# Light expert blocks spread over more heavy ones, and the add-back of gathered rows moved later, in a two-layer trunk with a mixture of experts

**Profiler page.** How to read it: one execution, slowest core, us unless ns; L and a number is a source line. 1 busy time by engine, 2 the same in 40 slices (tenths; PEclk the granted TensorE clock), 3 DMA queues, 4 the chain that set the end, 5 groups by cost and what they waited for, 6 DMA issues and landing times.

```text
span 1515.0 us, 22445 instructions
## 1 busy us (share of the span) xinstructions
PE 1476.6 (97%) x9550; PEld 1133.6 (75%) x9550; DVE 911.1 (60%) x665; ACT 734.3 (48%) x588; POOL 302.9 (20%) x295
## 2 busy tenths in 40 slices
PE   9999999999999999999999999999999999999997
PEld 8887889999998878886666666667666666666785
DVE  6555665655556866885555546555555555555686
ACT  5444455344336435774444445444444544444565
POOL 5599324500024401880000000000000000000100
PEclk9999999999999999999999999999999999999999
DMA  9645538765531164999999999999999999999993
GB/s 346 190 161 173 172 134 299 276 232 190 182 129 42 47 259 150 374 392 407 394 410 403 398 409 413 411 408 408 407 401 397 410 402 409 407 394 407 409 396 150
DMA packets 141597, 469.61 MB, mean 310 GB/s; under 512 B 8648, under 2 KB 21152, under 8 KB 129200
## 3 DMA queue, kind: packets, MB, share of 16 engines
q1 hardware_dynamic: 137424, 454.58, 78.3%
q0 software_dynamic: 3920, 13.44, 2.7%
q10 hardware_dynamic: 144, 0.07, 0.0%
HBM read 462.02 MB, written 15.21 MB: 315 GB/s over the span
## 4 chain that ended last, share of the span: by engine, by line
PE 73%; DMA 14%; DVE 6%; ACT 4%; issue 1%; POOL 1%; POOLq 0%; SPq 0%; ACTq 0%; DVEq 0%
PE PS L2066 70%; DMA weights_raw<-in_moe_w_up 8%; DVE weights_lo L1560 4%; DMA weights_raw<-in_moe_w_gate 4%; ACT weights_hi L1132 3%; PE PS L2281 1%; DMA row_back<-results_by_slot,pair_index 1%; DMA weights_raw<-in_moe_w_down 1%; POOL b_padded L950 1%; PE PS L2480 1%; ACT c_padded L1132 0%; DMA results_by_slot<-small_expert_rows 0%; DVE residual L1560 0%; DMA constants<-in_constants 0%; DVE residual L1955 0%
## 5 line engine op out<-in xcount | busy, mean ns | idle before, releaser
L1560 DVE TENSOR_TENSOR weights_lo<-weights_raw,weights_hi 128x2048 fp32r<-128x2048 f32 (+2 forms) x323 | 680.2, 2117 | 406.4 <-ACT weights_hi L1132 405.3
L1132 ACT ACTIVATE weights_hi<-weights_raw 128x2048 fp32r<-128x2048 f32 (+2 forms) x323 | 564.7, 1754 | 465.2 <-PE PS L2066 311.2
L2066 PE MATMUL PS<-weights_hi,gathered_hi 128*128 128x512 f32 (+1 forms) x640 | 240.2, 375 | 1.6 <-DVE weights_lo L1560 1.0
L2066 PE MATMUL PS<-weights_hi,gathered_lo 128*128 128x512 f32 (+1 forms) x640 | 234.5, 366 | 0.0
L2066 PE MATMUL PS<-weights_lo,gathered_hi 128*128 128x512 f32 (+1 forms) x640 | 234.2, 366 | 0.0
L2066 PE MATMUL PS<-weights_hi,act_transposed_hi 128*128 128x512 f32 x456 | 185.9, 408 | 2.3 <-DVE weights_lo L1560 2.3
L2066 PE MATMUL PS<-x_transposed_hi,weights_hi 128*128 128x256 f32 x640 | 181.2, 283 | 1.3 <-DVE weights_lo L1560 1.1
L2066 PE MATMUL PS<-weights_hi,act_transposed_lo 128*128 128x512 f32 x456 | 180.6, 396 | 0.0
L2066 PE MATMUL PS<-weights_lo,act_transposed_hi 128*128 128x512 f32 x456 | 180.0, 395 | 0.0
L2066 PE MATMUL PS<-x_transposed_hi,weights_lo 128*128 128x256 f32 x640 | 179.6, 281 | 0.0
L2066 PE MATMUL PS<-x_transposed_lo,weights_hi 128*128 128x256 f32 x640 | 179.6, 281 | 0.0
(11 more groups left out here) (330 smaller groups left out, 1453.4 us busy)
## 6 DMA issues: line engine op xcount, KB each, us to landing
weights_raw<-in_moe_w_up SPq DMA_DIRECT2D x127, 896.0 KB, 9.7
weights_raw<-in_moe_w_gate SPq DMA_DIRECT2D x125, 896.0 KB, 9.6
weights_raw<-in_moe_w_down SPq DMA_DIRECT2D x96, 1024.0 KB, 8.3
weights_raw<-in_ret_w_in SPq DMA_DIRECT2D x24, 1024.0 KB, 6.6
weights_raw<-in_moe_w_down SPq DMA_DIRECT2D x32, 512.0 KB, 9.0
weights_raw<-in_ffn_w_gate SPq DMA_DIRECT2D x14, 1024.0 KB, 5.1
weights_raw<-in_ffn_w_up SPq DMA_DIRECT2D x14, 1024.0 KB, 5.1
weights_raw<-in_ffn_w_down SPq DMA_DIRECT2D x14, 1024.0 KB, 4.9
```

Source lines behind the costliest of these rows:

```text
L1132: return nc.scalar.activation(o, i, ACT.Copy)
L1560: return nc.vector.tensor_tensor(o, a, b, op)
L2066: return nc.tensor.matmul(o, l, r, start=start, stop=stop)
```

**Timings so far.**

- median of three runs: 1515.26 us
- the profiled execution, its span: 1516.86 us, 1515.0 us
- TensorE busy / VectorE / ScalarE: 97% / 60% / 48%
- moved by DMA, mean: 469.6 MB, 310 GB/s
- TensorE waited for weight DMAs, 600 to 1515 us: 11.8 (up) + 6.4 (gate) + 0.7 (down) us in 31 waits
- TensorE waited for `weights_lo`, same stretch: 3.2 us in 6 waits
- `slot_rows` loads (one expert's token rows, 512 KB): x7, 7.7 us median from issue to landing
- TensorE on the last light block: ends at 1422.4 us
- TensorE on one heavy gate or up unit: 2.4 us

**Task.**

```python
def _moe(h, router, w_gate, w_up, w_down):      # 8 experts, D = 1024, F = 3584, float32
    logits = xf @ router
    top_logits, top_idx = lax.top_k(logits, 2)
    gates = jax.nn.softmax(top_logits, axis=-1)
    ...
    # each token row xb goes to its two experts e:
    y = (silu(xb @ w_gate[e]) * (xb @ w_up[e])) @ w_down[e]
    ...
    return jax.ops.segment_sum(y * slot_gate, slot_tok)
# h = h + moe; the output is rmsnorm(h) with norm_final
```

**Modification.** A light stage now takes eight heavy blocks instead of seven and eight in turn, so the last light block follows heavy block 110 instead of 104 (of 0 to 119). The four `add_back` steps of VectorE move from units 30, 33, 36 and 39 of the last heavy expert to its units 36, 38, 40 and 42. The order of the weight loads follows from the same function.

```diff
@@ small_positions
     for stage in range(len(LIGHT) * ESTEPS):
         for at in range(6):
             after[k] = 6 * stage + at
-            k += 2 if at == 3 else 1
-        k += stage % 2
+            k += 2 if at in (3, 5) else 1
     return after
@@ VectorE, first_pass
-                        if q == LAST and i in (30, 33, 36, 39):
-                            add_back(0, (i - 30) // 6, (i - 30) // 3 % 2)
+                        if q == LAST and i in (36, 38, 40, 42):
+                            add_back(0, (i - 36) // 4, (i - 36) // 2 % 2)
```

**After the run.** The edit cost 1.4% of the run time.

The changed kernel takes 1537.52 us (median of four runs, 1535.99 to 1537.75) against 1516.08 us before: a ratio of 1.0137, 95% interval 1.0118 to 1.0156. It is 21 us slower. The forecast was 1522 us, 8 in 10 between 1512 and 1529 us, and the measured time lies above that range. The profiled execution took 1537.39 us and has a span of 1535.6 us.

What follows compares the result with a forecast made beforehand. The weight stream was taken to set the pace from 600 to 1450 us, the light rows' late return the tail: landing at 1479 us plus 48 us, less some 5 us, gives 1522 us, 8 in 10 between 1512 and 1529 us.

Steps and rivals of the forecast that it cites:

- VectorE is held by the gathered rows, and TensorE starves: Tail: after only four splits VectorE arrives near 1463 us and stands about 15 us for rows landing about 1479 us.
- The reserve of split units: Tail, during VectorE's stand: TensorE has less than three split units, about 7 us, in hand.
- The wait for the slot rows is "mostly covered by the stream": Light expert 2's turn, ahead of the next heavy expert's: TensorE may stand 4 to 5 us, mostly covered by the stream.
- The last light block is late by 27 us: Before the tail: six more heavy blocks, 11 MB at about 405 GB/s, come ahead of the last light block: 27 us.
- The gathers land sooner, since the loads stop: Tail: loads stopping on a full ring let gathers land sooner; part of some 5 us taken off.
- VectorE catches up faster than the pace before: Tail after the landing: VectorE catches up faster than TensorE's pace; part of some 5 us off, beside 48 us for twelve units.
- the 5 us taken off: Tail: some 5 us off 1527 us, for gathers landing sooner and VectorE catching up faster than TensorE's pace.
- Spreading the light blocks gains about 4 us: 600 to 1450 us and heavy-only tail: spreading removes part of TensorE's weight waits and lag, 4 us, at most 10.

**Why the prediction was wrong in size and right in direction.**

The main cause of the slowdown of 21 us is a pair of waits made by the new places of the light blocks: VectorE stands 12.4 us for the gathered rows, ahead of its splits for TensorE, and TensorE stands 5.4 us for the slot rows (an expert's token rows, loaded into one buffer and turned by matmuls), while the weight stream stops. With the add-backs alone moved later, behind the landing of the rows, the kernel took 1524.35 us (13.2 us less than the changed one), with the two neighbouring turns of slot rows alone set apart 1530.11 us (7.4 us less), and with both 1517.31 us, 0.9999 (0.9989 to 1.0009) of the time before. Nothing is left to be explained beyond the interval, some 1.5 us either way.

Point by point:

- **VectorE is held by the gathered rows, and TensorE starves: right.** Forecast were about 15 us of hold after four splits; the trace has 12.4 us after four splits, and TensorE then waited 12.4 us for a split unit (it began 3.5 us later and ended 3.5 us later). The edit that removes only this hold gave 13.2 us. The reserve of split units lasted 3.5 us, not the 7 us forecast (VectorE's last split ended at 1472.8 us, TensorE stood from 1476.3 us), and the add and the split that followed the landing (3.3 us) used it up.
- **The wait for the slot rows is "mostly covered by the stream": wrong, and the main step that failed.** The prediction saw the wait of TensorE for a second expert's token rows, loaded into the same buffer (4 to 5 us; it was 5.4), and priced it near zero, as if the stream ran on meanwhile. The stream stopped instead: the copy of the turned rows stands ahead of the next split in ScalarE's program, ScalarE idled 11.5 us, VectorE 10.2 us, and SyncE waited 12.4 us for a split before it could issue the next load. TensorE had just two split units left to use when it went on, so one of the three places of the split ring was free by this count; what was missing was the split. From 930 to 950 us 2.97 MB were missing, 7.3 us of stream, and the time was not made up: 7.4 us by the run that took the wait away. No run puts the copy behind the next split, so how much of the 7.4 us hangs on that order is open.
- **The last light block is late by 27 us: mis-sized.** It was late by 37.4 us. Some 6 to 8 us are the stop of the stream above: with that stop taken away, the lag was 31.2 us (the turn of activations behind the last light block starts at 1453.6 instead of 1422.4 us), and 29.0 us with both edits. These two kernels do not differ up to there, so their 2.2 us are what two executions differ by. The 27 us came from the bytes alone; six heavy blocks are also TensorE's time, 12 units of 2.4 us or 28.8 us.
- **The gathers land sooner, since the loads stop: right.** 25.4 us behind the last light block instead of 29.5.
- **VectorE catches up faster than the pace before: wrong.** 50.4 us passed from the landing to the end, where 48 were forecast. At 1490 us TensorE ran at half clock (below), and VectorE's catching up did not show. The whole sum, with measured terms: 1422.4 + 37.4 + 25.4 + 50.4 = 1535.6 us, the span; forecast were 1422.4 + 27 + 29.5 + 48 - 5 = 1522 us. That sum gives a span too, and the time of an execution is 1.8 us longer, which the forecast left out.
- **The slot rows are not the whole miss.** With the two turns set apart the kernel still took 1530.1 us, 8 us above the forecast and just above its range. The terms of that profiled execution are 31.2 us for the light block (27 forecast), 25.4 us to the landing (29.5), 50.6 us to the end (48), nothing of the 5 us taken off beyond the sooner landing, and 1.8 us from span to time.
- **Spreading the light blocks gains about 4 us: wrong.** The 4 us stand in no term of the sum. With both waits mended the spreading gained nothing. TensorE's waits for weights fell by 3.1 us, and its waits for split units rose by 4.0 us. The stream ended at the same time as before, between 1485 and 1490 us: it is made of the same bytes and had hardly stopped in either kernel. The adds packed among the last splits can account for only 1.3 us of the 4.0, the part behind 1422 us, where VectorE was busy for 4.93 of 5 us at 1490 us; the other 2.7 us lie ahead of it, where no add stands. Their cause is open, and no run tried the adds at other places with the waits gone.

**What to carry to other kernels.**

An instruction in an in-order engine that waits for a far-off result has to be placed by the time at which the result lands, not by a count of loop steps: when the producer moves by twelve units and the consumer by six, the engine stands for about the difference (12.4 us here, for six units of 2.4 us), and whatever it feeds stands with it. After a change of an interleaving, list every single buffer that two streams share and look for two uses that have become neighbours. In a stretch that the weight stream bounds, a short stand of TensorE costs what the stream stops for, and this may be more than the stand itself (7.4 against 5.4 us here); look at which engine frees the ring's places, and at what it waits for in its own program. Moving work about in such a stretch can gain no more than TensorE's waits for weights; here they fell by 3.1 us, and none of it reached the time.

**What the runs showed of the hardware.**

Half clock after a stand: the changed kernel's TensorE stood 12.4 us, and the granted clock, 1.00 before it, was 0.50 from 1485 to 1490 us and 0.60 to 1495 us, that is the 1.2 GHz level and then back to 2.4 GHz. The stretches (busy time of TensorE, its weight loads, VectorE, ScalarE and GpSimd; granted clock, DMA share, GB/s) and then its matmuls, after:

```profile
1485.00:1490.00 5.00, 1.28 (x3) 1.12 (x4) 4.73 (x3) 0.00 (x0) 0.00 (x0) 0.50 0.07 13
1490.00:1495.00 5.00, 5.00 (x17) 4.44 (x17) 3.73 (x3) 1.36 (x1) 0.00 (x0) 0.60 0.98 380
```

```profile
1475.39 0.40 PE L2065 MATMUL PS<-weights_hi,gathered_lo 128*128 128x512 f32 x1
...
1489.71 0.63 PE L2065 MATMUL PS<-weights_hi,gathered_lo 128*128 128x512 f32 x1
...
1494.13 0.39 PE L2065 MATMUL PS<-weights_hi,gathered_lo 128*128 128x512 f32 x1
```

From 1488.7 to 1494.1 us 14 matmuls started, which take 2.9 us at the pace that follows; some 2.5 us are the price of the lower clock, an estimate from these rows. The Trainium skill ("TensorE: Matmul & The Clock Gate", Part 1) says that the clock gate of the array has only these two states and is in the lower one when the engine is idle; the trace agrees, with 0.50 and 1.00 on either side of the stand. The stand of 5.4 us at 925 us left the clock at 0.83 on average from 930 to 940 us.

The last of the four gathers that bring the tokens' rows back took 12.9 us beside a full weight stream (before; 12.9 and 12.8 us in the two kernels with late adds), 10.0 us where the stream stopped on its way (after) and 5.8 us where it had stopped ahead (the light blocks moved, the adds left at their old places); the store of the light rows took 5.5 and 2.6 us. The Trainium skill ("DMA: Bandwidth & Descriptors", Issuing engines are not separate DMA queues) has it that transfers issued by different engines end up on the same 16 DMA engines and interleave; these rows agree, since the loads were SyncE's and the gathers GpSimd's. A hold thus shortens itself: where VectorE arrived 21.5 us earlier, the rows landed 9.1 us sooner, and 12.4 us more of hold cost 5.1 us of time.
